# A hybrid decoder block in two phases: the depthwise convolution as Toeplitz matmuls over a time-major copy

## The chip, the cores and the metric

The kernel runs on the 8 NeuronCores of one Trainium2 chip. Each core takes 4096 of the 32768 positions (two whole sequences of 2048) and all of the weights, and no core talks to another. The metric is the device time of the slowest core, in microseconds. The kernel before was timed three times: 1846.40, 1847.46 and 1851.43 us, median 1847.46 us.

## The reference, cut to what matters

One layer: a pre-norm, one combined input projection, a convolution branch and a gated-linear-attention (GLA) branch, a gated merge, an output projection, a residual and a final norm.

```python
h = rms_norm(x, norm_g)                                  # x: (16, 2048, 1024) float32
c_val, c_gate, c_z, q, k, v, g_lr, g_r, m_conv, m_gla = split(h @ w_in)
# convolution branch
u = c_val * sigmoid(c_gate)                              # GLU, 1024 channels
u = causal_depthwise_conv(u, conv_w) + conv_b            # 31 taps over positions, one filter per channel
u = silu(layer_norm(u, ln_g, ln_b)) * silu(c_z)          # the norm runs over the 1024 channels
y_conv = u @ w_conv_out
# GLA branch: 4 heads, dk 128, dv 256, per-channel decay a_t from g_lr
#   S_t = diag(a_t) S_{t-1} + k_t^T v_t,  o_t = q_t S_t  (computed by chunks)
y_gla = (rms_norm(o) * silu(g_r)) @ w_gla_out
y = sigmoid(m_conv) * y_conv + sigmoid(m_gla) * y_gla
out = rms_norm(x + y @ w_out, final_g)
```

The convolution reads the 30 positions before each position, so a block of 32 positions depends on itself and on the block of 32 before it, and on nothing else. The layer norm needs the convolution of all 1024 channels before it can be applied to one.

## The kernel before, in words

A core works through 8 tiles of 512 positions (`T`). A scheduler class `Sched` takes the operations in the order in which the Python code calls them, appends each to the program of its engine (PE, ACT, DVE, POOL, SP), and derives the semaphore waits from the buffers that the operations read and write. So each engine runs its operations strictly in the order of the code, and SP issues nearly all DMAs in that order too.

**Weights.** The weights come as 96 units of 128 x 1024 float32 in DRAM (a unit holds 128 output channels, or a quarter of a 512-wide block). GpSimd's DMA queue casts each unit once to bfloat16 in a DRAM scratch `w_b` (`issue_casts`, L269). `unit`/`units` take the units in a fixed order in every tile, and `ensure` (L295, on SP) keeps a ring `wn` of 18 units in SBUF filled ahead of TensorE. Every tile loads all 96 units again.

**A tile** (`tile`) runs on TensorE in this order. `glu`: 16 units, per 128 channels a gate and a value projection of 8 matmuls each (L325), a tanh on ACT, and one VectorE operation that writes `u`. V projection (`wide_tm`, L545). Convolution: `glu` has stored `u` to a DRAM scratch `usc`; `shift` (L407) reads it back four times with offsets of one position, so that 32 channels x 4 offsets fill the 128 partitions of `u4`; `conv_mm` (L416) does 32 matmuls per 128 channels, 32 output columns of the array each, four of them side by side, with diagonal tap blocks from a weight unit. `conv_stat` (L435) sums the channels and their squares with matmuls against ones, `conv_rstd` and `ln` normalise. Then q and k (`qk`, L325), the GLA gate `r` (L545), the GLA steps with the `c_z` and `m_conv` projections as fillers between them, the three projections per channel group `g_wco`, `g_mg`, `g_wgo` with `pre_elem` and `pre_pe` of the next tile (load, norm and TensorE transposes of x into `hT`, L370) between them, and the output projection `wout` (L686) with the final norm.

**The first tile** has a special place: its projections wait for casts that are still running, since the order of units is the same in every tile and all 96 are used in it.

What the change and the prediction touch: `issue_casts`, `ensure`, `unit`, `pre_load`, `pre_elem`, `pre_pe`, `glu`, `shift`, `conv_mm`, `conv_stat`, `conv_rstd`, `ln`, `wide_tm`, `gate_in`, `gate_z`, `tile`, and the lines that start the first tile.

## Time and profile before

| | |
|---|---|
| median of 3 timed runs | 1847.46 us |
| profiled execution: span of its slowest core (core 2) | 1856.7 us |
| the 8 cores of that execution | 1835.5 to 1856.7 us |
| TensorE matmuls busy | 1501.1 us (81%) |
| VectorE / ScalarE / GpSimd busy | 656.8 / 666.6 / 400.8 us |
| DMA moved | 324.53 MB, mean 175 GB/s |
| mean granted TensorE clock, both dies | 0.932 and 0.933 |

The page of the profile is of one execution and gives its span from the first to the last instruction; the time of that same execution outside its span is not listed, and the span lies 9.2 us over the median of the timed runs. In the page's slices each digit is a tenth of busy time in a fortieth of the span (46.4 us). The engines are out of step at the beginning: seven of the forty slices hold little TensorE work, and the DMA row is full there. From then on the picture repeats with the tile.

### The profile page before, as it was taken

How to read it: one execution, taken by the hardware profiler on the slowest of the kernel's cores; microseconds unless marked ns; L12 is line 12 of the kernel's file. 1: busy time of each engine (PE TensorE's matmuls, PEld its weight loads, DVE VectorE, ACT ScalarE, POOL GpSimd, SP SyncE). 2: the span in 40 equal slices, each digit the busy share in tenths (PEclk: the TensorE clock that was granted, in tenths of full speed). 3: DMA queues.
4: the chain of work that ended last, by engine and by line, in shares of the span. 5: the costliest groups of instructions: out<-in, count | busy, mean ns of one | idle time of the engine just before them, and what ended most of it. 6: DMA issues, size and time to landing. Idle time of an engine off the chain costs nothing.

```text
span 1856.7 us, 29222 instructions; the slowest of 8 cores (1835.5 to 1856.7 us)
## 1 busy us (share of the span) xinstructions
PE 1501.1 (81%) x9440; PEld 716.2 (39%) x9440; DVE 656.8 (35%) x1032; ACT 666.6 (36%) x1160; POOL 400.8 (22%) x618
## 2 busy tenths in 40 slices
PE   0434102998999989998999899998999899989996
PEld 0111001444445434543444344443454344434442
DVE  1202000443434343434254334434343434343533
ACT  1201001453255334533354325533453345433531
POOL 0202000322132222222042213222322222220412
PEclk9867556999999999999999999999999999999998
DMA  6989998654875468554946496557755594649451
GB/s 111 150 145 156 107 115 148 206 195 145 214 201 187 154 196 234 157 193 130 268 144 217 117 234 208 177 155 222 200 183 174 169 252 144 202 136 267 151 173 54
DMA packets 172627, 324.53 MB, mean 175 GB/s; under 512 B 19648, under 2 KB 60736, under 8 KB 171712
## 3 DMA queue, kind: packets, MB, share of 16 engines
q1 hardware_dynamic: 171072, 297.37, 54.9%
q0 software_dynamic: 1408, 25.30, 12.3%
q8 instruction: 81, 1.33, 0.3%
q14 instruction: 66, 0.54, 0.1%
HBM read 322.20 MB, written 50.86 MB: 201 GB/s over the span
## 4 chain that ended last, share of the span: by engine, by line
PE 66%; SPq 8%; DVE 6%; issue 6%; DMA 6%; ACT 4%; POOL 3%; another core or an unknown queue 3%; DVEq 0%; POOLq 0%; ACTq 0%
PE ps_pb L325 28%; PE ps_pb L335 12%; PE ps_pb L545 11%; PE ps_pb L416 6%; PE ps_pb L686 4%; SPq L407 4%; SPq L295 3%; DMA usc<-sb_u 2%; DMA w_b<-w 2%; DMA sb_xa<-x 2%; DVE sb_big L469 2%; DVE sb_big L635 2%; ACT sb_HP L671 1%; SPq L400 1%
## 5 line engine op out<-in xcount | busy, mean ns | idle before, releaser
L325 PE MATMUL ps_pb<-sb_hT,sb_wn 128*128 128x512 bf16 x3072 | 708.4, 387 | 86.2 <-DMA sb_wn<-w_b 45.1
L325 PEld LDWEIGHTS ps_pb<-sb_hT,sb_wn 128*128 128x128 bf16 x3072 | 302.1, 99 | 455.2 <-issue 123.9
L416 PE MATMUL ps_pb<-sb_big,sb_wn 128*32 128x512 bf16 x2048 | 130.5, 394 | 146.6 <-DMA sb_wn<-w_b 128.6
L335 PE MATMUL ps_pb<-sb_big,sb_wn 128*128 128x512 bf16 x1024 | 237.3, 379 | 10.5 <-DVE sb_big L635 10.5
L545 PE MATMUL ps_pb<-sb_wn,sb_hT 128*128 128x512 bf16 x1024 | 226.6, 382 | 9.9 <-DVE sb_u L395 9.9
L455 POOL TENSOR_TENSOR sb_U<-sb_U,sb_FP 128x512 f32<-128x512 f32 x64 | 90.2, 1439 | 394.8 <-DVE sb_FP L441 394.8
L545 PEld LDWEIGHTS ps_pb<-sb_wn,sb_hT 128*128 128x128 bf16 x1024 | 100.7, 98 | 133.2 <-issue 14.2
L335 PEld LDWEIGHTS ps_pb<-sb_big,sb_wn 128*128 128x128 bf16 x1024 | 98.1, 98 | 124.7 <-issue 14.2
L416 PEld LDWEIGHTS ps_pb<-sb_big,sb_wn 128*32 128x32 bf16 x2048 | 60.6, 99 | 207.2 <-issue 166.2
L429 DVE CAST sb_HP<-sb_U 128x512 bf16<-128x512 f32 x64 | 27.4, 427 | 282.2 <-ACT sb_U L421 282.2
L819 POOL TENSOR_TENSOR sb_yb<-sb_FP 128x512 bf16<-128x512 f32 x64 | 81.0, 1265 | 208.2 <-DVE sb_FP L816 208.2
L421 ACT ACTIVATE sb_U<-ps_pb,sb_pp 128x512 f32<-128x512 f32 x64 | 44.0, 687 | 216.4 <-PE ps_pb L416 216.3
L572 POOL TENSOR_SCALAR sb_Rbf<-sb_Tst,sb_gar 128x256 bf16<-128x256 f32 x128 | 65.8, 531 | 251.5 <-DVE sb_Tst L616 251.5
L686 PE MATMUL ps_pb<-sb_wn,sb_yb 128*128 128x512 bf16 x512 | 112.9, 379 | 2.3 <-issue 2.3
L390 ACT ACTIVATE sb_FP<-ps_pb 128x512 f32<-128x512 f32 x64 | 38.2, 598 | 201.2 <-PE ps_pb L325 193.0
L395 DVE SCALAR_TENSOR_TENSOR sb_u<-sb_FP,ps_pb 128x512 bf16<-128x512 f32 x64 | 44.0, 688 | 184.7 <-POOL sb_u L393 87.3
L809 ACT ACTIVATE sb_FP<-ps_pb 128x512 f32<-128x512 f32 x64 | 38.3, 598 | 184.5 <-PE ps_pb L325 157.7
L635 DVE SCALAR_TENSOR_TENSOR sb_big<-ps_pb,sb_sso,sb_sgr 128x256 bf16<-128x256 f32 x128 | 61.9, 484 | 87.3 <-POOL sb_sso L630 76.9
L361 DVE SCALAR_TENSOR_TENSOR sb_hb<-sb_xa,sb_ssx,sb_Gn 128x1024 bf16<-128x1024 f32 x32 | 41.1, 1285 | 138.4 <-POOL sb_ssx L358 138.4
L398 POOL COPY sb_halo<-sb_u 128x30 bf16<-128x30 bf16 x64 | 49.4, 771 | 138.0 <-DVE sb_u L395 138.0
L686 PEld LDWEIGHTS ps_pb<-sb_wn,sb_yb 128*128 128x128 bf16 x512 | 49.6, 98 | 64.3 <-issue 5.6
L816 DVE SCALAR_TENSOR_TENSOR sb_FP<-sb_FP,ps_pb 128x512 f32<-128x512 f32 x64 | 43.9, 686 | 80.5 <-PE ps_pb L335 79.4
(90 smaller groups left out, 1477.2 us busy)
## 6 DMA issues: line engine op xcount, KB each, us to landing
sb_wn<-w_b SPq DMA_DIRECT2D x768, 256.0 KB, 4.1
sb_big<-usc SPq DMA_DIRECT2D x256, 135.0 KB, 5.8
w_b<-w POOLq DMA_DIRECT2D x17, 1024.0 KB, 54.4
sb_xa<-x SPq DMA_DIRECT2D x32, 512.0 KB, 4.6
sb_U<-x SPq DMA_DIRECT2D x32, 512.0 KB, 4.9
out<-sb_U SPq DMA_DIRECT2D x32, 512.0 KB, 6.6
usc<-sb_u SPq DMA_DIRECT2D x64, 136.0 KB, 6.9
w_b<-w POOLq DMA_DIRECT2D x14, 512.0 KB, 32.1
```

The source lines that it names most:

```text
L295: S.op("sp", lambda e, slot=slot, uid=uid: e.dma_start(out=wn[:, slot, :], in_=w_b[uid]), reads=[B["w_b"][uid]], writes=[B["wn"][slot]], d ...
L325: S.op("pe", lambda e, bi=bi, kc=kc, wap=wap: e.matmul(pb[bi][:], lhsT=wap[:, kc * 128:(kc + 1) * 128], rhs=hT[:, hbuf, kc, :], start=(kc ...
L335: S.op("pe", lambda e, bi=bi, kc=kc, wap=wap: e.matmul(pb[bi][:], lhsT=wap[:, kc * 128:(kc + 1) * 128], rhs=src[:, kc, :], start=(kc == 0) ...
L398: S.op("pool", lambda e, ub=ub, c=c: e.tensor_copy(out=halo[:, c, 0:30], in_=u[:, ub, 512:542]), reads=[B["u"][ub]], writes=[B["halo"][c]])
L407: S.op("sp", lambda e, c=c, g=g, src=src: e.dma_start(out=u4[32 * g:32 * g + 32, c, :, 0:540], in_=src), reads=[B["usc"][ub]], writes=[B[" ...
L416: S.op("pe", lambda e, cbk=cbk, j=j, b=b, c=c, wap=wap: e.matmul(pb[cbk][32 * b:32 * b + 32, :], lhsT=wap[:, b * 256 + j * 32:b * 256 + j ...
L455: S.op("pool", lambda e, c=c: e.tensor_tensor(out=U1[:, c, :], in0=U1[:, c, :], in1=FP[:, MU, :], op=ALU.subtract), reads=[B["U1"][c], B[" ...
L545: S.op("pe", lambda e, bi=bi, kc=kc, s=s, wap=wap: e.matmul(pb[bi][:], lhsT=hT[:, hbuf, kc, s * 128:(s + 1) * 128], rhs=wap[:, (kc % 2) * ...
L572: S.op("pool", lambda e, p=p, h=h, s=s: e.tensor_scalar(out=Rbf[:, p, h, :], in0=Tst[:, h, :], scalar1=gar[:, h, s:s + 1], scalar2=1.0, op ...
L635: S.op("dve", lambda e, h=h, ob=ob, oc=oc: e.scalar_tensor_tensor(out=on[:, p, h * 256:(h + 1) * 256], in0=pb[ob][:, oc:oc + 256], scalar= ...
L686: S.op("pe", lambda e: e.matmul(pb[bi][:], lhsT=yb[:, kc, s * 128:(s + 1) * 128], rhs=wap[:, (kc % 2) * 512:(kc % 2) * 512 + 512], start=( ...
L819: S.op("pool", lambda e, c=c, t1=t1, g2=g2: e.tensor_tensor(out=yb[:, c, :], in0=FP[:, t1, :], in1=FP[:, g2, :], op=ALU.add), reads=[B["FP ...
```

## The change: what it does

The order of the work is cut in two.

**Phase 1** runs over all 8 tiles before anything else. It loads and normalises x and keeps the transposed `hT` of all 8 tiles in SBUF (tiles 2 to 7 are also written to DRAM, `h_dump`, and read back in phase 2 by `h_load`). The 16 GLU weight units are cast straight into the SBUF ring by GpSimd's DMA queue (`load_first`) and stay there. Channel groups 0 to 2 go tile by tile (with `pre_elem` and `pre_pe` of the next tile between them), groups 3 to 7 group by group with the 8 tiles inside.

**The convolution** is done per 128 channels for all 4096 positions at once. After `glu` a VectorE `transpose` (32 x 32 blocks) writes `u` into `uT`: partition = 32 x (channel block) + position within a block of 32, free axes = sequence, block of 32 positions, channel. It is written as the transpose emits it, contiguous. For each of the 32 channels of a block, `conv_bank` takes a 128 x 128 block-diagonal Toeplitz matrix (4 channel blocks x 32 x 32, current block and block before) as weights and streams 128 columns of `uT` (2 sequences x 64 blocks) with a step of 32 elements. The Toeplitz matrices are built by VectorE copies (`expand`) from `taps`, which the host packs. ACT copies each PSUM bank to `cstg`, a second VectorE transpose (its source read with a step) brings the result back to channel-major, and SP stores it to a DRAM scratch `uc_d` in float32; phase 2 loads it into `U1`.

**Phase 2** runs the rest per tile, without GLU and convolution: V, r, q and k, GLA, the projections, `wout`. 72 units per tile are streamed. The channel sums of the layer norm are formed by adds on GpSimd and VectorE during the tile before (`stat_c`), split into a high and a low bfloat16 half, and summed over partitions by 4 matmuls (`stat_fin`).

**Casts** of the 72 remaining units are single-unit DMAs that are paced: `cast(1, [ub])` reads a buffer that the GLU step wrote. 6 stand in the first part of phase 1, 40 in the second, 26 in the first tile of phase 2. SBUF regions are used twice, by layers; the class `Buf` carries the waits over.

```diff
+        def load_first(uid):
+            S.op("pool", lambda e: e.dma_start(out=wn[:, uid, :], in_=w_f[uid]), writes=[B["wn"][uid]],
+                 dma_sem=newsem("wf%d" % uid))
...
+        def cast(n=1, after=()):
+            for _ in range(n):
+                m = cast_pos[0]
+                if m >= N2:
+                    return
+                S.op("pool", lambda e, m=m: e.dma_start(out=w_b[m], in_=w_f[N1 + m]),
+                     reads=list(after), writes=[B["w_b"][m]], dma_sem=newsem("cn%d" % m))
+                cast_pos[0] += 1
...
         def glu(t, c):
...
+            S.op("dve", lambda e: e.scalar_tensor_tensor(
+                out=u[:, k, :], in0=th[:, k, :], scalar=1.0, in1=pb[bv][:], op0=ALU.add, op1=ALU.mult),
+                reads=[PB[bv], B["th"][k]], writes=[B["u"][k]])
+            S.op("dve", lambda e: e.transpose(
+                out=uT[:, sl, sq_, j0:j0 + 16, :],
+                in_=u[:, k, :].rearrange("p (j c) -> p j c", j=16)),
+                reads=[B["u"][k]], writes=[B["uT"][sl]])
+            return B["u"][k]
...
+        def conv_bank(c, b):
+            n = c * 4 + b // 2
+            if b % 2 == 0:
+                expand(n + 1)
+            sl, k = c % 4, n % 2
+            bi = next_pbank()
+            for q in range(4):
+                for pz in range(2):
+                    S.op("pe", lambda e, q=q, pz=pz: e.matmul(
+                        pb[bi][:, q * 128:(q + 1) * 128].rearrange("p (s j) -> p s j", s=2),
+                        lhsT=TZ[:, k, (b % 2) * 4 + q, pz, :], rhs=uT[:, sl, :, 1 - pz:65 - pz, 4 * b + q],
+                        start=(pz == 0), stop=(pz == 1)),
+                        reads=B["TZ"][4 * k:4 * k + 4] + [B["uT"][sl]], writes=[PB[bi]])
+            S.op("act", lambda e: e.activation(
+                out=cstg[:, c % 2, 4 * b:4 * b + 4, :].rearrange("p a b -> p (a b)"), in_=pb[bi][:],
+                func=AF.Copy, scale=0.5), reads=[PB[bi]], writes=[B["cstg"][c % 2]])
...
+        def conv_out(n):
...
+                S.op("dve", lambda e, c=c, t=t, r=r: e.transpose(
+                    out=ucv[:, r, :].rearrange("p (j c) -> p j c", j=16),
+                    in_=cstg[:, c % 2, :, 16 * t:16 * t + 16].rearrange("p c j -> p j c")),
+                    reads=[B["cstg"][c % 2]], writes=[B["ucv"][r]])
+                S.op("sp", lambda e, c=c, t=t, r=r: e.dma_start(out=uc_d[t, c], in_=ucv[:, r, :]),
+                     reads=[B["ucv"][r]], writes=[B["uc"][t][c]], dma_sem=uc_sems[r])
...
+            def in_v(i):
                 if t == 0:
+                    conv_bank(7, i)
+                    cast(1, [B["vT"][i % 4]])
+                    if i % 2 == 1:
+                        conv_out(1)
+                        u1_load(0, i // 2)
+                elif i < 4:
+                    store(t - 1, i)
...
+        for t in range(n_tiles):
+            nx = t + 1 < n_tiles
+            for c in range(NA):
+                glu(t, c)
...
+            if t >= 2:
+                cast(1)
...
+        todo = [(0, 1), (2, 3), (4,), (5,), (6,)]
+        ensure(NR)
+        for c in range(NA, 8):
+            banks = [(cc, b) for cc in todo[c - NA] for b in range(8)]
+            per = len(banks) // 8
+            for t in range(n_tiles):
+                ub = glu(t, c)
+                for cc, b in banks[per * t:per * t + per]:
+                    conv_bank(cc, b)
+                conv_out(2)
+                cast(1, [ub])
...
+            ensure(2 * c + 2 + NR)
         for t in range(n_tiles):
             tile(t)
```

**TensorE's order**, first the kernel before, from the start of its program: L370 transposes x, L484 and L495 are the decay gate, L325 the GLU, L545 the V projection, L416 and L435 the convolution and its sums.

```order
L370 MATMUL ps_pb<-sb_identb,sb_hb 128x128 x32
L484 MATMUL ps_pb<-sb_hT,sb_wglr 32x512 x8
L495 MATMUL ps_pb<-sb_glr,sb_gw 128x512 x4
L325 MATMUL ps_pb<-sb_hT,sb_wn 128x512 x128
L545 MATMUL ps_pb<-sb_wn,sb_hT 128x512 x64
L416 MATMUL ps_pb<-sb_big,sb_wn 32x512 x64
L435 MATMUL ps_pb<-sb_HP,sb_onesb 32x512 x8
```

Now, TensorE at the passage from the first to the second part of phase 1: L459 transposes x, L420 is the GLU (`hTx` and `hT` hold the tiles' normalised inputs), L525 the convolution.

```order
L420 MATMUL ps_pb<-sb_hTx,sb_wn 128x512 x16
L459 MATMUL ps_pb<-sb_identb,sb_hb 128x128 x16
L420 MATMUL ps_pb<-sb_hTx,sb_wn 128x512 x48
L420 MATMUL ps_pb<-sb_hT_62,sb_wn 128x512 x16
L525 MATMUL ps_pb<-sb_uT,sb_TZ 128x128 x16
```

The GLU of a tile no longer stands as one block of 128 matmuls ahead of V; it is spread over phase 1, with 16 (later 8) convolution matmuls of 128 columns between two GLU steps.

**GpSimd's order** at the last casts, in the kernel before: L269 is a cast, L393 and L398 copy the convolution's halo, L455 belongs to the layer norm and L572 to the GLA, all of the first tile.

```order
L269 DMA w_b<-w 16x16384
L393 COPY sb_u<-sb_halo 128x30
L398 COPY sb_halo<-sb_u 128x30
L269 DMA w_b<-w 32x16384 x13
L269 DMA w_b<-w 16x16384
L455 TENSOR_TENSOR sb_U<-sb_U,sb_FP 128x512 x4
L572 TENSOR_SCALAR sb_Rbf<-sb_Tst,sb_gar 128x256 x4
```

Now, from the last channel group of phase 1 into the first tile of phase 2: L345 is a cast, L335 a load of taps, L565 and L568 add up the channels for the layer norm.

```order
L345 DMA w_b<-w 16x8192 x8
L335 DMA sb_taps<-tz 128x2048
L345 DMA w_b<-w 16x8192 x10
L883 MEMSET sb_Tst 128x1024
L884 MEMSET sb_tail 128x4
L345 DMA w_b<-w 16x8192 x8
L725 TENSOR_SCALAR sb_Rbf<-sb_Tst,sb_gar 128x256 x4
L345 DMA w_b<-w 16x8192 x2
L565 TENSOR_TENSOR sb_acc<-sb_U_77 128x512
```

The last 54 units were handed over in 14 DMAs at one point; now each unit is a DMA of its own, behind a step of TensorE's, down to the q and k projections of the first tile.

**SP's order** in the kernel before, at the start: L346 loads x, L295 weights, L400 and L407 are the convolution's trip through DRAM.

```order
L346 DMA sb_xa<-x 128x1024 x4
L295 DMA sb_wn<-w_b 128x1024 x19
L400 DMA usc<-sb_u 128x544
L295 DMA sb_wn<-w_b 128x1024 x2
L400 DMA usc<-sb_u 128x544
L407 DMA sb_big<-usc 32x4x540 x4
```

Now, from the first to the second part of phase 1: L315 loads x, L469 writes `hT` out, L389 loads weights, L551 stores the convolution's output.

```order
L315 DMA sb_xa<-x 128x1024 x4
L469 DMA h_d<-sb_hTx 128x4096 x2
L389 DMA sb_wn<-w_b 128x1024 x2
L551 DMA uc_d<-sb_ucv 128x512 x10
L389 DMA sb_wn<-w_b 128x1024 x8
L551 DMA uc_d<-sb_ucv 128x512 x16
```

In phase 1 SP issues no streamed weights between the GLU steps any more; it carries x, `hT` and the convolution's results, and begins to fill the ring for phase 2.

## Rows read from the trace of the kernel before

**Rows 1.** The page's 40 slices: busy tenths, granted clock, DMA.
```profile
PE   0434102998999989998999899998999899989996
PEclk9867556999999999999999999999999999999998
DMA  6989998654875468554946496557755594649451
```

**Rows 2.** Windows of 50 us: engines' busy time, granted clock, DMA share, GB/s.
```profile
core 2: us, PE busy (x) PEld busy (x) DVE busy (x) ACT busy (x) POOL busy (x), PEclk, DMA share, GB/s
100.00:150.00 50.00, 25.99 (x96) 10.27 (x96) 2.58 (x4) 2.39 (x4) 2.42 (x6) 0.73 0.92 149
250.00:300.00 50.00, 0.00 (x0) 0.00 (x0) 0.00 (x0) 0.00 (x0) 0.00 (x0) 0.50 0.97 109
1000.00:1050.00 50.00, 49.35 (x259) 23.04 (x258) 17.51 (x23) 19.48 (x28) 13.09 (x16) 1.00 0.51 152
```

**Rows 3.** Waits in 0 to 330 us: waiter <- releaser: total, times, longest.
```profile
PE ps_pb L416 <- DMA sb_wn<-w_b: 128.6, 3, 87.7
PE ps_pb L370 <- DVE sb_hb L361: 53.6, 4, 39.4
PE ps_pb L325 <- DMA sb_wn<-w_b: 45.1, 3, 25.4
```

**Rows 4.** Chain that ended last, in order of time: start, us, what.
```profile
495.61 13.81 PE ps_pb L545 x64
...
1683.88 13.81 PE ps_pb L545 x64
```

**Rows 5.** Timeline of TensorE, tile 3: start, us, instruction, idle before.
```profile
892.34 13.98 PE L545 MATMUL ps_pb<-sb_wn,sb_hT 128*128 128x512 bf16 x64
907.06 3.64 PE L416 MATMUL ps_pb<-sb_big,sb_wn 128*32 128x512 bf16 x64 [0.74 <-issue]
...
928.05 13.97 PE L325 MATMUL ps_pb<-sb_hT,sb_wn 128*128 128x512 bf16 x64 [0.23 <-issue]
...
1009.64 0.61 PE L370 MATMUL ps_pb<-sb_identb,sb_hb 128*128 128x128 bf16 x8
1010.09 1.89 PE L335 MATMUL ps_pb<-sb_big,sb_wn 128*128 128x512 bf16 x8
```

**Rows 6.** DMA queues in 200 to 250 us: packets, MB, share of 16 engines.
```profile
q0 software_dynamic: 248, 5.37, 97.3%
q1 hardware_dynamic: 248, 0.24, 3.0%
```

**Rows 7.** DMA issues in 150 to 200 us: count, KB each, median us to landing.
```profile
sb_wn<-w_b SPq DMA_DIRECT2D x4, 256.0 KB, 98.1
usc<-sb_u SPq DMA_DIRECT2D x3, 136.0 KB, 83.7
```

**Rows 8.** DMA queue and weight loads in one tile, 1090 to 1288 us.
```profile
q1 hardware_dynamic: 21508, 37.20, 64.0%
...
sb_wn<-w_b SPq DMA_DIRECT2D x96, 256.0 KB, 3.9
```

**Rows 9.** Timeline of the start: first x, first transposes.
```profile
34.15 1.28 ACT L352 ACT_TABLE_LOAD   x1 [34.15 <-DMA sb_xa<-x]
...
39.36 1.01 PE L370 MATMUL ps_pb<-sb_identb,sb_hb 128*128 128x128 bf16 x8 [39.36 <-DVE sb_hb L361]
```

**Rows 10.** Groups by line: busy, mean ns of one, idle before and releaser.
```profile
L395 DVE SCALAR_TENSOR_TENSOR sb_u<-sb_FP,ps_pb 128x512 bf16<-128x512 f32 x64 | 44.0, 688 | 184.7 <-POOL sb_u L393 87.3 <-PE ps_pb L325 81.9 <-ACT sb_FP L390 11.8
L429 DVE CAST sb_HP<-sb_U 128x512 bf16<-128x512 f32 x64 | 27.4, 427 | 282.2 <-ACT sb_U L421 282.2
L679 DVE SCALAR_TENSOR_TENSOR sb_U<-sb_U,sb_ssx,sb_Gf 128x1024 f32<-128x1024 f32 x32 | 41.1, 1285 | 79.1 <-POOL sb_ssx L676 79.1
L421 ACT ACTIVATE sb_U<-ps_pb,sb_pp 128x512 f32<-128x512 f32 x64 | 44.0, 687 | 216.4 <-PE ps_pb L416 216.3
```

More of the change, by code:

```diff
@@ L70, in add @@
                 deps[k] = tok[2]
+        for b in list(reads) + list(writes):
+            assert not b.dead, b.name
+            if b.olds:
+                b.take()
         for b in reads:
@@ L713, in wout @@
                 add(bi, 0, s)
+            if more:
+                stat_fin()
             sl = units(t, U_WO(1), 4)
@@ L769, in tile @@
-            wide_tm(t, U_GR(1), sgr, B["sgr"], AF.Silu, False)
+                if t == 0:
+                    cast(1, [B["qs"][h] if h < 4 else B["ks"][h - 4]])
+                    if h == 0:
+                        stat_c(7)
+                        stat_split()
+                    if h == 2:
+                        stat_fin()
+            if t == 0:
+                cast(N2)
+                for c in range(8):
+                    ln(c)
+            if t >= 1 and more:
+                h_load(t + 1)
@@ L821, in g_wgo @@
                      reads=[B["FP"][t1], B["FP"][g2]], writes=[B["yb"][c]])
+            if more:
+                for c in range(8):
+                    u1_load(t + 1, c)
             for c in range(8):
```

715 lines of the change are left out of this document (401 added, 314 removed).

## The prediction, made before the changed kernel was run

> **What bounds the kernel now.** I read the page's slices first. The granted clock and the DMA row say that there are two kernels in one span: up to slice 7 (325 us) TensorE is mostly idle, its clock falls from its high level to the low one, and DMA is full; from there on TensorE is at eight or nine tenths and DMA at five to seven [rows 1]. The 50 us windows put numbers to it: at 250 to 300 us no engine does anything, the clock stands at 0.50 and DMA at 0.97; in the middle of a tile TensorE is busy 49.35 of 50 us at 1.00 with DMA at 0.51 [rows 2]. So the steady tile is TensorE's, and the beginning is DMA's. The waits up to 330 us name it: TensorE waits 128.6 and 45.1 us for weights, and 53.6 us for the first x [rows 3].
>
> The weights wait because they are being cast. At 200 to 250 us the cast queue q0 holds the 16 engines for 97.3% and moves 5.37 MB; a unit is 0.262 MB in bfloat16, so 20.5 units in 48.65 us, **2.37 us per unit**, and 228 us for 96. The hardware queue q1 gets 248 packets against q0's 248, and they carry 0.24 MB against 5.37 MB [rows 6]: the two queues are served packet by packet in turn, and a cast's packet is some 20 times as large. A transfer that needs many small packets crawls while casts are queued; weights landed after 98.1 us and `usc` stores after 83.7 us [rows 7], against 3.9 us for weights in a steady tile [rows 8].
>
> The chain gives the period: V begins at 495.61 us in tile 1 and at 1683.88 us in tile 7, so 198.0 us per tile [rows 4]. Eight of them are 1584 us; the other 273 us of the span are the start.
>
> **The change, part by part.**
>
> *Phase 2's tile.* A 512-column matmul is 13.81/64 = 0.216 us [rows 4]. GLU leaves the tile: 128 x 0.216 = 27.6 us. Convolution with its sums stands between V's end (892.50 + 13.81 = 906.3; the 0.74 idle before 907.06 says the same) and q at 928.05: 21.7 us. A group of 8 transposes takes 1010.09 - 1009.64 = 0.45 us, 56 ns each [rows 5]; four groups leave: 1.8 us. `stat_fin` adds 4 x 0.216 = 0.9. The tile becomes 198.0 - 27.6 - 21.7 - 1.8 + 0.9 = 147.8 us. The last tile, from V's start to the end, is 1856.7 - 1683.88 = 172.8 now and 151.1 without the convolution. Phase 2: 7 x 147.8 + 151.1 = 1186, plus the last channel group's convolution in the first tile, 64 x 0.056 = 3.6: **1189 us**.
>
> What hides the rest of the tile: 72 units, h, `U1`, x and the output are 26.2 MB. A steady tile moved 37.20 MB in 0.64 x 198 = 126.7 us of DMA, 294 GB/s [rows 8]; so 89 of 147.8 us. The layer norm's adds go to GpSimd, ACT and VectorE, whose load per tile hardly changes. `stat_fin` is a new wait of TensorE's, with half of `wout` queued behind it; its sums are finished some 14 us earlier (half of `wout`'s 64 matmuls and `g_wgo(7)`), so nothing; without that cover four VectorE operations of 0.69 us, 2.8 us per tile, 19 us in all.
>
> *Phase 1 on TensorE.* 64 GLU steps x 16 x 0.216 = 221 us; transposes of tiles 1 to 7, 224 x 0.056 = 12.6; 448 convolution matmuls of 128 columns. The nearest row is the transposes, 128 columns and a fresh weight load each, 56 ns: 25 us. Start: x landed at 34.15 us behind four constants, and the first transposes ran at 39.36 [rows 9]; now x is the first DMA, with six single casts (6 x 2.37 = 14 us) beside it; I take the first GLU matmul at 29 us (bounds 20 and 45). Phase 1 ends at 29 + 259 = 288 us. **TensorE alone: 288 + 1189 = 1477 us.**
>
> The strided reads have no row. Below, 56 ns contiguous is the floor, so nothing is gained; above, I let each column cost four, that is a 512-column matmul, 0.216 us: 512 x 0.16 = 82 us. I take 0, since the row of the same shape is nearest and since DMA (below) covers it; without that cover 82 us are paid.
>
> *VectorE in phase 1.* Per GLU step in its densest part: one 0.688 us operation, one transpose into `uT`, four quarter-partition copies, two transposes back. No row has a transpose; bounds for 512 elements are the cast's 427 ns and the 1285 ns of 1024 elements [rows 10]. With 0.69 each and copies of 0.35: 4.2 us against TensorE's 3.45 + 16 x 0.056 = 4.35. With the upper ends 0.69 + 3 x 1.29 + 4 x 0.43 = 6.3: 16 steps x 1.9 = 31 us over TensorE, again covered by DMA. ACT gets two 687 ns evictions [rows 10] beside the tanh of each step: free.
>
> *DMA until the last cast has landed.* This is what I expect to decide. Casts: 72 x 2.37 = 171 us. Direct casts of 16 GLU units and 8 tap loads (two units each): 32 x between 1.78 us (512 KB of float32 at 294 GB/s) and 2.37: 57 to 76, I take 67. At 294 GB/s: x 16.8 MB, `hT` out 6.3, convolution results out 16.8, constants 1.9, 42 weight units (24 used by the end of q and k, 18 ahead) 11.0, `U1` 2.1: 54.9 MB, 187 us. Sum 425 us; begun at 2, the last cast can't land much before 427 us. TensorE alone would stand at the end of q and k at 288 + 3.6 + 24 x 1.73 = 333. The difference is 94 us; a ring of 18 units lets TensorE run up to 31 us on, so 63 to 94. I take **78 us**, paid as waits in phase 1's second part (on VectorE's ring of four result buffers, then on PSUM banks) and in the first tile (on weights and on `stat_fin`, whose data go out to DRAM and back). The pacing of the casts can't remove it; it moves the wait.
>
> Sum: 1477 + 78 = 1555 us of span. The span of before lies 9 us over the median of the timed runs, so 1555 - 9 = **1546 us**.
>
> **A page that speaks against it.** The Trainium skill, SBUF — State Buffer, Door 1: The DMA port swizzle, says that SBUF works in 16-byte lines and that each access that crosses to a new line pays a penalty, so a step is free up to 8 bfloat16 elements. Here the step is 32, every column is a new line. No row of before has a strided moving operand, and the page gives no size for the penalty; it is the third rival below.
>
> **The rivals.**
> 1. *DMA hides.* The casts fit in the gaps, as q1's does in a steady tile (64% [rows 8]). For it: the casts are paced by TensorE, and the 2.37 us come from casts of four units; single ones may run beside the hardware queue. Against: shares of 97.3 and 3.0% [rows 6] add up to one engine set, not more. 1477 + 8 for a less than perfect start - 9 = 1476 us. Chance 0.20.
> 2. *Casts starve the hardware queue.* One packet for one packet [rows 6]: while casts are queued, the last channel group's results need 84 us to be stored [rows 7] and as much to come back, and TensorE's `stat_fin` in the first tile stands behind both, with 40 matmuls of k queued behind it. Against: the casts wait for TensorE's steps, so the queue drains when it stalls, which limits it to a part of that; I set 60 us on top: 1606 us. Chance 0.17.
> 3. *Strided reads bind.* With DMA hidden and each column at four, 1477 + 82 + 8 - 9 = 1558 us; TensorE would be busy with L525 where my forecast has it waiting. Chance 0.06.
> 4. *Slower than before: VectorE's transposes.* If a 32 x 32 block transpose with a stepped source ran several times slower than a copy, VectorE would set phase 1's second part. To reach 1847 us that part must grow by 300 us over my 163 + 78, to 541 us for 40 steps, 13.5 us each; less 0.69 and some 1 us of copies, and with 2.25 transposes a step (40 + 50 over 40), 5.2 us per transpose. That is seven times a 688 ns operation. Against: no VectorE row of 512 elements is over 1.3 us. Chance 0.03.
>
> **How the numbers follow.** My forecast, 1546 us, has 0.54; its own range is 1515 to 1585 us (direct casts 57 to 76, the ring's 31 us, the start's 20 to 45). Rival 3 falls into it. To leave out no more than 2 in 10 the range reaches to rival 1 below and past rival 2 above: 1475 to 1630 us. 0.3% (5.5 us) is about what a measurement of this kernel can tell from no change; all cases but the fourth are faster by far more: 0.96 faster, 0.01 within, 0.03 slower.
>
> **What would show it.** Phase 2: V to V 148 us in tiles 2 to 7; if 155 or more, a new wait (look at `stat_fin` and the first V matmuls). Phase 1: L525 at 56 ns per matmul says that the stride is free; 100 or more that it is not. L494 and L547 near 0.7 us. q0 at 2.4 us per cast, DMA share at 0.95 or more from 50 us until the last cast, which lands near 425 us. TensorE's waits before then should add up to some 80 us, its clock at the low level after them; if DMA's share is 0.8 there, rival 1 is right; if `stat_fin` (L591) alone waits over 50 us, rival 2. The forecast is wrong if phase 1 ends before 300 us, or if a steady tile of phase 2 differs from 148 us by more than 4.

## The result, and the profile after

The changed kernel takes 1692.12 us (median of 4 runs, 1690.82 to 1707.69) against 1849.45 for the kernel before on the same chip: a ratio of 0.9164, interval 0.912 to 0.9207. The forecast was 1546 us with a range of 1475 to 1630; the sign is right, the time is 146 us over it and outside the range. Some medians below hold an execution in a slower state, with a lower granted clock on the cores of one die; the ratios leave those out, so kernels are compared by ratio, and 0.001 of ratio is 1.85 us.

The profiled execution spans 1689.2 us on core 4, where the prediction had 1555. By stages (each bound is read from the chain of waits or the timeline; V of a tile is counted from its first matmul):

| stage | predicted us | measured us |
|---|---|---|
| first GLU matmul | 29 | 29.24 |
| phase 1, first part, to its end | 125 | 171.4 |
| phase 1, second part | 163 | 243.7 |
| tile 0 of phase 2, V to V | 151.4 | 208.7 |
| tiles 1 to 6, V to V | 147.8 | 150.3 |
| last tile, from its V to the end | 151.1 | 163.6 |
| DMA term, set on top | 78 | no place of its own |

The page's slices of the changed kernel, which answer to [rows 1]:

```profile
PE   3687999999926989998999999899989989998995
PEclk9899999999958999998999999999999989999998
DMA  7698266555995646654564556456455646645441
```

The idle start is gone, and one gap is left, in the twelfth slice (465 to 507 us): TensorE 2, clock 5, DMA 9. That is tile 0. Three stretches of core 4 in numbers, against [rows 2]: the first part, the second part, and the beginning of tile 0.

```profile
core 4: us, PE busy (x) PEld busy (x) DVE busy (x) ACT busy (x) POOL busy (x), PEclk, DMA share, GB/s
0.00:175.00 175.00, 120.03 (x656) 58.89 (x656) 73.39 (x88) 82.88 (x124) 44.95 (x95) 0.91 0.75 186
175.00:415.00 240.00, 236.86 (x1084) 113.48 (x1084) 133.66 (x244) 57.36 (x97) 25.51 (x47) 0.98 0.55 124
415.00:525.00 110.00, 63.93 (x285) 29.24 (x284) 59.22 (x74) 40.25 (x53) 36.16 (x47) 0.79 0.92 187
```

In the second part TensorE is busy 236.86 of 240 us and DMA has 45% to spare. That is the opposite of the forecast, in which DMA held this part. The chain that ended last shows with what TensorE is busy there; then the trip of the last channel group through DRAM in tile 0, and the period of the steady tiles [rows 4]:

```profile
160.94 13.99 PE ps_pb L420 x64
```

```profile
189.84 3.46 PE ps_pb L420 x16
193.30 3.46 PE ps_pb L525 x16
```

```profile
443.17 9.13 DMA uc_d<-sb_ucv
453.55 21.57 DMA uc_d<-sb_ucv
479.56 12.93 DMA sb_U<-uc_d
```

```profile
785.43 24.08 PE ps_pb L697 x104
935.21 24.28 PE ps_pb L697 x104
```

A GLU step of 16 matmuls of 512 columns takes 3.46 us, and so do 16 convolution matmuls of 128 columns: **0.217 us each, four times the 56 ns that I took from the transposes.** (The second part begins with the last of the four GLU steps at 160.94, so at 171.4.)

The rows of L697 with 104 matmuls give the period, but each begins with the 25th matmul of its V. V itself begins here, in tile 0 and in tile 1:

```profile
415.10 1.89 PE L697 MATMUL ps_pb<-sb_wn,sb_hT 128*128 128x512 bf16 x8
623.81 3.62 PE L697 MATMUL ps_pb<-sb_wn,sb_hT 128*128 128x512 bf16 x16
```

So tile 0 takes 208.7 us, 57 more than forecast. The expectations below put it at 67, counted to the row at 633.76. V of tile 7 begins at 1525.61, so the last tile is 12.5 us over: 4.4 of them are a wait of V's matmuls (L697) for the adds of the `wout` before (L849), which in the kernel before stood ahead of the GLU and so outside this term.

TensorE's waits up to 180 us and from there to 640 us, which answer to [rows 3]:

```profile
PE ps_pb L459 <- DVE sb_hb L450: 36.4, 13, 16.6
PE ps_pb L420 <- ACT sb_hTx L462: 11.3, 6, 2.0
```

```profile
PE ps_pb L591 <- DVE sb_hl L581: 33.3, 1, 33.3
PE ps_pb L754 <- DVE sb_atm L741: 11.3, 2, 10.3
```

20.3 us of the first row (16.6 the longest) stand before the first GLU matmul: that is the start, which the forecast has. Weights, which stood first before, are not in the list. L591 is `stat_fin` in tile 0, at the end of the trip shown above.

Groups of instructions and the DMA queues in 177 to 415 us, which answer to [rows 10] and [rows 6], and the hardware queue in one steady tile [rows 8]:

```profile
L547 DVE STREAM_TRANSPOSE sb_ucv<-sb_cstg 128x512 f32<-128x512 f32 x48 | 48.2, 1042 | 8.5 <-ACT sb_cstg L530 8.0
L510 DVE COPY sb_TZ<-sb_taps 32x512 bf16<-32x512 bf16 x115 | 31.6, 275 | 1.2
L494 DVE STREAM_TRANSPOSE sb_uT<-sb_u 128x512 bf16<-128x512 bf16 x39 | 27.7, 711 | 4.5 <-DVE sb_u L491 0.5
```

```profile
q0 software_dynamic: 2112, 13.37, 35.3%
q1 hardware_dynamic: 8928, 16.26, 19.7%
```

```profile
q1 hardware_dynamic: 12842, 26.33, 55.2%
```

The two queues together hold the engines for 55.0% of the second part; stores of results land after 3.5 us there.

### The profile page after: what moved, and what is told of

Same layout as the page of the kernel before. It is cut to its first block, busy times and chain, and to the rows that moved or that the text cites. A ratio compares the mean times of both kernels' runs of the same rounds, so it can differ in the third digit from the quotient of the medians.

```text
span 1689.2 us, 24588 instructions; the slowest of 8 cores (1674.8 to 1689.2 us)
## 1 busy us (share of the span) xinstructions
PE 1486.7 (88%) x7424; PEld 706.4 (42%) x7424; DVE 811.4 (48%) x1296; ACT 670.9 (40%) x1181; POOL 452.3 (27%) x611
## 4 chain that ended last, share of the span: by engine, by line
PE 67%; DVE 10%; issue 7%; DMA 5%; ACT 5%; POOL 4%; SPq 0%; DVEq 0%; POOLq 0%; ACTq 0%
PE ps_pb L420 31%; PE ps_pb L433 12%; PE ps_pb L697 11%; PE ps_pb L525 6%; PE ps_pb L842 2%; DMA sb_xa<-x 2%; DMA uc_d<-sb_ucv 2%; ACT sb_HP L827 2%; DVE sb_aconv L623 2%; DVE sb_on L788 2%; DVE sb_Xr L849 1%; DVE sb_hb L450 1%; POOL sb_sso L783 1%; POOL sb_ssx L832 1%; PE ps_pb L754 1%
## 5 line engine op out<-in xcount | busy, mean ns | idle before, releaser
L420 PE MATMUL ps_pb<-sb_hT,sb_wn 128*128 128x512 bf16 x2304 | 531.0, 384 | 3.6 <-ACT sb_hT L462 3.6
L420 PEld LDWEIGHTS ps_pb<-sb_hT,sb_wn 128*128 128x128 bf16 x2304 | 226.3, 99 | 267.2 <-issue 16.7
L697 PE MATMUL ps_pb<-sb_wn,sb_hT 128*128 128x512 bf16 x1024 | 240.6, 396 | 28.0 <-DVE sb_Xr L849 28.0
L420 PE MATMUL ps_pb<-sb_hTx,sb_wn 128*128 128x512 bf16 x768 | 183.5, 396 | 11.5 <-ACT sb_hTx L462 11.3
L697 PEld LDWEIGHTS ps_pb<-sb_wn,sb_hT 128*128 128x128 bf16 x1024 | 102.5, 101 | 163.5 <-issue 54.3
L842 PE MATMUL ps_pb<-sb_wn,sb_yb 128*128 128x512 bf16 x512 | 116.7, 382 | 17.8 <-POOL sb_yb L980 15.5
L433 PE MATMUL ps_pb<-sb_aconv,sb_wn 128*128 128x512 bf16 x512 | 120.9, 379 | 9.8 <-DVE sb_on L788 9.8
L420 PEld LDWEIGHTS ps_pb<-sb_hTx,sb_wn 128*128 128x128 bf16 x768 | 78.0, 102 | 107.9 <-issue 26.8
L525 PE MATMUL ps_pb<-sb_uT,sb_TZ 128*128 128x128 bf16 x512 | 118.9, 393 | 2.9 <-DVE sb_TZ L510 2.9
L491 DVE SCALAR_TENSOR_TENSOR sb_u<-sb_th,ps_pb 128x512 bf16<-128x512 f32 x64 | 44.0, 687 | 160.6 <-PE ps_pb L420 140.1
L433 PE MATMUL ps_pb<-sb_agla,sb_wn 128*128 128x512 bf16 x512 | 119.6, 379 | 0.0
L345 POOL DMA_DIRECT2D w_b<-w x72 | 37.7, 524 | 271.0 <-DVE sb_u L491 227.7
L788 DVE SCALAR_TENSOR_TENSOR sb_on<-ps_pb,sb_sso,sb_sgr 128x256 bf16<-128x256 f32 x128 | 61.9, 484 | 86.7 <-POOL sb_sso L783 76.7
L842 PEld LDWEIGHTS ps_pb<-sb_wn,sb_yb 128*128 128x128 bf16 x512 | 49.5, 98 | 82.6 <-issue 26.5
L525 PEld LDWEIGHTS ps_pb<-sb_uT,sb_TZ 128*128 128x128 bf16 x512 | 57.2, 112 | 57.0 <-issue 3.4
```

Of the source, the lines that this page charges most:

```text
L420: S.op("pe", lambda e, bi=bi, kc=kc, wap=wap: e.matmul(pb[bi][:], lhsT=wap[:, kc * 128:(kc + 1) * 128], rhs=hap[:, kc, :], start=(kc == 0) ...
L433: S.op("pe", lambda e, bi=bi, kc=kc, wap=wap: e.matmul(pb[bi][:], lhsT=wap[:, kc * 128:(kc + 1) * 128], rhs=src[:, kc, :], start=(kc == 0) ...
L491: S.op("dve", lambda e: e.scalar_tensor_tensor(out=u[:, k, :], in0=th[:, k, :], scalar=1.0, in1=pb[bv][:], op0=ALU.add, op1=ALU.mult), rea ...
L525: S.op("pe", lambda e, q=q, pz=pz: e.matmul(pb[bi][:, q * 128:(q + 1) * 128].rearrange("p (s j) -> p s j", s=2), lhsT=TZ[:, k, (b % 2) * 4 ...
L697: S.op("pe", lambda e, bi=bi, kc=kc, s=s, wap=wap: e.matmul(pb[bi][:], lhsT=hap[:, kc, s * 128:(s + 1) * 128], rhs=wap[:, (kc % 2) * 512:( ...
L788: S.op("dve", lambda e, h=h, ob=ob, oc=oc: e.scalar_tensor_tensor(out=on[:, p, h * 256:(h + 1) * 256], in0=pb[ob][:, oc:oc + 256], scalar= ...
```

## The experiments

For most kernels three times are enough to place a gain: the first convolution matmul, the first V of tile 0, and the first V of tile 1, each on the slowest core of its run (two cores for the pairs). The ratio is to the kernel before.

| kernel | ratio | first conv. | V tile 0 (second part) | V tile 1 (tile 0) |
|---|---|---|---|---|
| changed | 0.9164 | 177.8 | 415.1 (237.3) | 623.8 (208.7) |
| channel by channel | 0.9021 | 187.0 | 397.2 (210.1) | 609.0 (211.8) |
| pairs, core 1 / core 2 | 0.8916 | 180.2 / 176.0 | 373.9 (193.8) / 355.2 (179.1) | 583.8 (209.8) / 560.0 (204.8) |
| cleared start | 0.9048 | 160.2 | 397.2 (236.9) | 609.4 (212.2) |
| group 7 before tile 0 | 0.9165 | 174.7 | 425.3 (250.6) | 627.2 (201.9) |
| two casts per step, late | 0.9113 | 177.3 | 427.8 (250.5) | 621.3 (193.4) |
| the same, casts freed | 0.9124 | 178.1 | 428.3 (250.2) | 613.9 (185.5) |
| casts spread | 0.9019 | 173.4 | 416.4 (243.0) | 605.2 (188.8) |
| parts together | 0.8654 | 161.9 | 376.4 (214.4) | 557.6 (181.2) |

**1. Which step costs what.** Only the address that TensorE reads is changed.

```diff
+            step = {0: 1, 1: 2, 2: 4, 3: 8, 4: 16, 5: 32}.get(c)
+                mv = flat[:, 0:128 * step].rearrange("p (a b) -> p a b", b=step)[:, :, 0]
+            elif c == 6:
+                mv = flat[:, 0:4096].rearrange("p (a b) -> p a b", b=64)[:, :, 0:2]
-                        lhsT=..., rhs=uT[:, sl, :, 1 - pz:65 - pz, 4 * b + q],
+                        lhsT=..., rhs=mv if mv is not None else uT[...],
```

> The changed kernel, with the convolution's matmuls reading other addresses of the time-major copy: channel group 0 reads 128 adjacent elements, groups 1 to 5 read 128 elements with a step of 2, 4, 8, 16 and 32, group 6 reads pairs of adjacent elements, a pair every 64, and group 7 is unchanged. The output of the convolution is not the reference's. Same weights, same 128 columns, same PSUM regions. Theory A (each column that lies in a new line of SBUF costs more): about 56 ns per matmul for step 1, 217 ns for step 32 and for the unchanged group; pairs at half of the excess, about 137 ns. By the Trainium skill (SBUF - State Buffer, Door 1: The DMA port swizzle) the price begins past a step of 8. Theory B (the 217 ns come from the weight load of each matmul, or from writing a quarter of a PSUM bank): 217 ns in every group.

Timeline of core 7, the convolution's groups in order: step 1, 2, 4, 8, then (8 matmuls at a time) 16, 32, pairs, unchanged.

```profile
189.17 1.06 PE L533 MATMUL ps_pb<-sb_uT,sb_TZ 128*128 128x128 bf16 x16
206.60 1.07 PE L533 MATMUL ps_pb<-sb_uT,sb_TZ 128*128 128x128 bf16 x16
228.08 2.02 PE L533 MATMUL ps_pb<-sb_uT,sb_TZ 128*128 128x128 bf16 x16
264.78 3.79 PE L533 MATMUL ps_pb<-sb_uT,sb_TZ 128*128 128x128 bf16 x16
298.39 2.02 PE L533 MATMUL ps_pb<-sb_uT,sb_TZ 128*128 128x128 bf16 x8
340.29 1.89 PE L533 MATMUL ps_pb<-sb_uT,sb_TZ 128*128 128x128 bf16 x8
377.55 1.05 PE L533 MATMUL ps_pb<-sb_uT,sb_TZ 128*128 128x128 bf16 x8
408.33 1.90 PE L533 MATMUL ps_pb<-sb_uT,sb_TZ 128*128 128x128 bf16 x8
```

Each row has a modelled end of 0.16 us (of the changed kernel 16 take 3.64 and 8 take 1.90 us, so 8 take 1.74). Less that, one matmul takes 56 and 57 ns at steps 1 and 2, 116 at 4, 227 at 8, 232 at 16, 217 at 32, and 111 for pairs. Theory B falls: weights and PSUM regions were the same, and the price changed with the address alone. Theory A stands in kind; pairs cost less than its 137 ns. One number fits all rows within 7%: 1.7 ns for each stretch of 8 adjacent elements (16 bytes) that is touched, if that is more than the columns cost. 128 columns touch 16, 32, 64 and 128 such stretches at steps 1, 2, 4 and 8, and 64 as pairs. By these prices the matmuls of the second part are 32 us cheaper; 8.5 us come back as TensorE's waits for the Toeplitz matrices (`TZ`), and the second part of core 7 is 24 us shorter (213.1 for 237.3): what the stride costs stands on TensorE's path. The whole kernel ran 1678 us, in one execution.

The Trainium skill (SBUF — State Buffer, Door 1: The DMA port swizzle) says that SBUF works in lines of 16 bytes and that a step is free up to 8 bfloat16 elements. The line fits these rows; the limit does not: here step 4 already doubles the matmul and step 8 pays the full price.

**2. Adjacent reads, VectorE writes with a step.**

```diff
-        uT = sb("uT", [128, 4, 2, 65, 32], BF16, ...)
+        uT = sb("uT", [128, 4, 32, 2, 65], BF16, ...)
-                out=uT[:, sl, sq_, j0:j0 + 16, :],
+                out=uT[:, sl, :, sq_, j0:j0 + 16].rearrange("p c j -> p j c"),
-                        rhs=uT[:, sl, :, 1 - pz:65 - pz, 4 * b + q],
+                        rhs=uT[:, sl, 4 * b + q, :, 1 - pz:65 - pz],
```

> The changed kernel with the time-major copy laid out channel by channel: VectorE's transpose now writes with a step, and TensorE reads two runs of 64 adjacent elements per matmul. Theory A (the stride costs 0.16 us for each of 512 matmuls, all on TensorE's path): L525 at about 56 ns, 72 us less in phase 1's second part and 10 less in tile 0, so 1605 to 1625 us against 1692. Rival 1 (VectorE pays instead): the transpose at L494 grows from 711 ns to 1.3 us or more, VectorE becomes the bound of phase 1's second part, and less than half of the 82 us is gained: over 1650 us. Rival 2 (DMA is the next bound right behind TensorE, as the prediction had it): L525 at 56 ns, but TensorE waits for weights and results in their place, 1660 to 1692 us.

0.9021 (0.8994 to 0.9048), 1672 us: 26 us less, neither theory A's 72 to 82 nor nothing; rival 1. TensorE's matmul is down to 57 ns (8 in 0.62 us, less the 0.16), and the transpose at L494 costs 2420 ns instead of 711. VectorE's transpose from 175 to 420 us, and TensorE's longest wait for VectorE:

```profile
L494 DVE STREAM_TRANSPOSE sb_uT<-sb_u 128x512 bf16<-128x512 bf16 x42 | 101.6, 2420 | 4.8 <-DVE sb_u L491 0.5
```

```profile
PE ps_pb L525 <- DVE sb_TZ L510: 28.4, 17, 8.6
```

**3. Pairs: neither pays.** The copy as [channel pair, sequence, block, 2]: VectorE writes two adjacent elements, TensorE reads with a step of 2.

```diff
+        uT = sb("uT", [128, 4, 16, 2, 65, 2], BF16, ...)
+                out=uT[:, sl, :, sq_, j0:j0 + 16, :].rearrange("p h j l -> p j h l"),
+                        rhs=uT[:, sl, (4 * b + q) // 2, :, 1 - pz:65 - pz, (4 * b + q) % 2],
```

> The changed kernel with the time-major copy in pairs of channels: address = channel pair, sequence, block, channel within the pair. VectorE's transpose writes two adjacent elements at a time, TensorE reads with a step of 2. From the run with other steps (step 1: 1.22 us per 16 matmuls, step 2: 1.23) TensorE's price is that of adjacent elements, so L525 about 56 ns. Theory A2 (VectorE pays per line that it writes to, TensorE per line that it reads): L494 between 711 ns and the 2420 ns that it took with every element in another line, about 1.5 us; VectorE stays under TensorE's 4.35 us per GLU step, so phase 1's second part gains more than with the channel-by-channel copy, 50 to 72 us, and the time is 1630 to 1650 us. Rival (tile 0 gives it back): phase 1 ends 60 us earlier, but the wait at L591 in tile 0 grows by 10 to 40 us, since the last casts and results are behind DMA; 1655 to 1680 us.

0.8916 (0.8852 to 0.8979), 1650 us. TensorE's matmuls at full clock (core 2), and VectorE's group on core 1:

```profile
180.45 1.12 PE L525 MATMUL ps_pb<-sb_uT,sb_TZ 128*128 128x128 bf16 x16
```

```profile
L494 DVE STREAM_TRANSPOSE sb_uT<-sb_u 128x512 bf16<-128x512 bf16 x64 | 45.6, 713 | 7.1 <-DVE sb_u L491 0.5
```

60 ns for a matmul, and 713 ns for the transpose: VectorE pays nothing for pairs, less than I expected. The second part is 58 us shorter on core 2 and 44 on core 1. The difference of the two goes with the granted clock, 0.95 against 0.79 from 175 to 300 us with TensorE busy for most of both:

```profile
core 2: us, PE busy (x) PEld busy (x) DVE busy (x) ACT busy (x) POOL busy (x), PEclk, DMA share, GB/s
175.00:300.00 125.00, 110.52 (x746) 60.79 (x747) 90.87 (x173) 40.05 (x67) 16.15 (x30) 0.95 0.81 169
```

```profile
core 1: us, PE busy (x) PEld busy (x) DVE busy (x) ACT busy (x) POOL busy (x), PEclk, DMA share, GB/s
175.00:300.00 125.00, 113.89 (x652) 58.82 (x651) 82.07 (x155) 35.52 (x60) 13.94 (x25) 0.79 0.71 150
```

Tile 0 should be 10 us shorter too and is not (204.8 to 209.8): its L591 wait grew from 33.3 to 43.0 us on core 1 and to 39.5 on core 2. So the rival is right for tile 0 in kind (it expected 10 to 40 us more there), and theory A2 for the second part.

**4. The start.** In the first part's round of 8 tiles the bias is loaded at tile 2 and used at tile 6 (both were at tile 1); the taps (from tile 4) and the six casts (one at each of tiles 2 to 7) are all issued at tile 6.

```diff
-            if t == 1:
-                bias_setup()
+            if t == 2:
+                bias_load()
+            if t == 6:
+                bias_setup()
-            if t == 4:
...
-            if t >= 2:
-                cast(1)
+            if t == 6:
+                load_taps(0)
+                load_taps(1)
+                cast(6)
```

> The changed kernel with the start cleared: the bias load waits no longer in front of ACT (issued at GLU step 2, used at step 6), and the tap loads and six casts of phase 1's first part are issued at its step 6 rather than from step 2 on. Theory C (phase 1's first part is 45 us late because transfers that are not yet needed stand in front of x and the bias): the 11 us that ACT waits for the bias and the 16 us that VectorE waits for x go, 11 to 27 us less, 1665 to 1681 us. Rival D (the first part is bound by the serial chain of norm, transposes and PSUM copies of the next tile, ACT and VectorE between two GLU steps): the waits move to that chain, less than 8 us gained.

0.9048 (0.903 to 0.9066): 21 us. The first convolution matmul comes 17.6 us earlier. Theory C is right, in the middle of its range: behind the first GLU matmul TensorE's wait for the norm falls from 16.1 to 2.4 us. Of what remains of the first part's 46 us, 15.1 are TensorE's waits for ACT's PSUM copies, a link of rival D's chain; the rest was not separated.

> The kernel with the cleared start, and in phase 1's first part x is normalised one tile earlier, so that ACT's and VectorE's norm of a tile is finished a whole tile before TensorE transposes it. Theory D (TensorE's wait at L459 for the norm, 22 us in the kernel with the cleared start, is the length of that chain): the wait falls to 5 us or less and the time by 12 to 20 us against that kernel, to 1656 to 1664 us. Rival (x arrives late: DMA at 0.8 to 0.95 in 75 to 150 us): the wait stays within 5 us of 22.

0.9044 (0.901 to 0.9078), within the interval of the kernel without it: a miss. Of the 22.3 us that TensorE waits for the norm with the cleared start, 20 stand before the first GLU matmul and 2.4 behind it, so there was next to nothing to gain; I had read the sum and not where it lies.

**5. What holds tile 0.** First the place of the last group's convolution (`conv_bank(7, b)` and `conv_out(1)` eight times ahead of the tiles).

> The changed kernel with the convolution of the last channel group run before tile 0 of phase 2 rather than between its V steps; its results are brought back two per V step. Theory E (tile 0 is 67 us longer than the others because the last group's results make a trip through DRAM in front of the layer norm's sums, at L591): the wait of 33 us at L591 goes, 20 to 33 us less. Rival F (tile 0 is held by DMA, which is at a share of 0.9 there with casts and weights): the wait at L591 turns into waits for weights, at most 8 us gained. The convolution's own 13.9 us only move from tile 0 to phase 1.

0.9165 (0.9148 to 0.9182), no change. The wait at L591 is 35.4 us: handing the results over earlier does not bring them back earlier. Theory E falls, and F's waits for weights do not appear either. Then the casts, `cast(2 if c >= 5 else 1, [ub])`:

> The changed kernel with two casts per GLU step in the last three channel groups of phase 1, so that two casts rather than 26 are left for tile 0 of phase 2. Theory F (the 33 us that TensorE waits at L591 in tile 0 come from DMA: casts, U1, results and weights at a share of 0.9 to 1.0 from 425 to 500 us): the wait falls to 10 us or less, phase 1's second part is no longer since its DMA share is 0.5 to 0.65; 20 to 33 us less, 1659 to 1672 us. Rival (the layer norm's chain of adds on GpSimd and VectorE sets L591): the wait stays above 25 us, less than 8 us gained.

0.9113 (0.9061 to 0.9165): about 9 us, which the two intervals do not separate from nothing. The wait at L591 falls to 10.9 us, as theory F says, and tile 0 by 15, but the second part grows by 13 (the 20 us in the next expectation are counted to a later matmul of V). VectorE's waits there name a suspect: each cast declares that it reads `u`, so the next write of `u` waits until the cast has landed.

```profile
DVE sb_u L491 <- DMA w_b<-w: 50.5, 16, 6.6
```

So the same kernel with that declared read taken over by a one-column memset:

```diff
+        def gate(b):
+            S.op("pool", lambda e: e.memset(tick[:], 0.0), reads=[b], writes=[B["tick"]])
-                cast(2 if c >= 5 else 1, [ub])
+                gate(ub)
+                cast(2 if c >= 5 else 1)
```

> The kernel with two casts per GLU step in the last three channel groups, with one edit: a cast no longer declares that it reads the GLU step's buffer u; a one-column memset on GpSimd's queue ahead of it does, so the casts start as before, but the next write of u need not wait until they have landed. In the kernel without this edit VectorE waits 50.5 us for casts (16 times, L491) in phase 1's second part and 20 us of what tile 0 gains are lost there. Theory W (those 20 us come from the declared read, not from DMA's share of 1.0): VectorE's waits for casts go to 0, V of tile 0 is as early as in the changed kernel (about 415 us), L591's wait stays near 11 us: 1660 to 1672 us. Rival F2 (DMA itself is full in 300 to 425 us): VectorE or TensorE waits as long for stores and taps, 1678 to 1690 us.

0.9124 (0.9086 to 0.9163): theory W falls. VectorE no longer waits for casts, and waits for stores instead (27.3 us, 9.8 before this edit), and V of tile 0 is still 13 us later than in the changed kernel. The cast queue from 300 to 425 us, in the changed kernel and in this one:

```profile
q0 software_dynamic: 1062, 7.44, 38.9%
```

```profile
q0 software_dynamic: 1609, 11.90, 83.2%
```

38.9% of 125 us for 7.44 MB is 1.71 us per unit of 0.262 MB; 83.2% for 11.90 MB is 2.29. **A cast costs more of the engines when casts stand in line.** The changed kernel shows it too, in tile 0 (415 to 525 us), where the engines are at 0.92 and casts that are handed over one by one overlap:

```profile
q0 software_dynamic: 864, 7.08, 50.3%
```

That is 2.05 us per unit. With the load spread, `cast(1 + t % 2, [ub])` from the start of the second part:

> The changed kernel with 60 casts instead of 40 in phase 1's second part, one and two per GLU step by turns from its start, so that 6 are left for tile 0. Against two per step in the last 24 steps (DMA share 1.0 in 300 to 400 us, L591's wait from 33 to 11 us, TensorE's waits and V of tile 0 later by 20 us) the load is even, about 0.8. Theory F: the wait at L591 falls to 11 us or less without new waits in phase 1's second part, 15 to 22 us less, 1670 to 1677 us. Rival (every cast that is moved is paid where it goes, since stores and loads of taps are served packet by packet with it): as before, less than 10 us.

0.9019 (0.9 to 0.9038): 27 us, more than I expected. L591 waits 12.1 us and the second part grows by 6 where the late casts cost 13. Last, the sums themselves moved (`stat_c(7)`, `stat_split`, `stat_fin` and `ln` behind the first eight GLA fillers, m_conv before c_z):

> The changed kernel with the layer norm's sums of tile 0 (adds of the last channel group, split, the four matmuls at L591, ln) moved from the middle of q and k to behind the first half of the GLA steps; to have work in front of them the m_conv projections come before the c_z projections in every tile. No transfer and no cast is moved. Theory T (in tile 0 TensorE waits 33 us at L591 because the last group's results come back late, with 5 units of k and the GLA steps queued behind it that need nothing of them): the wait falls under 8 us and 20 to 30 us are gained, 1662 to 1672 us. Rival F (DMA is the bound of tile 0, and taking the wait away uncovers waits for weights): TensorE waits for w_b or wn instead, less than 10 us gained.

0.9077 (0.9046 to 0.9109): 16 us, but not in tile 0, which takes 208.9 us; theory T falls. The steady tiles are 1.8 us shorter each: with m_conv first, TensorE's waits at L754 and L433 fall by 12 us over six of them. In tile 0 L591 waits 2.6 us, and others take its place; only 8.7 us of them are rival F's waits for weights, the longer ones are for ACT:

```profile
PE ps_pb L797 <- ACT sb_kts L745: 14.1, 1, 14.1
PE ps_pb L420 <- ACT sb_sgr L706: 12.0, 3, 7.7
PE ps_pb L420 <- DMA sb_wn<-w_b: 8.7, 2, 7.2
```

**6. The price of queued casts**, `cast(46)` ahead of the second part:

> The changed kernel with the 46 casts from the start of phase 1's second part on handed over at one point instead of one per GLU step, on the start of that part. The prediction's price (2.37 us per unit when casts are queued, and one packet of the hardware queue for one packet of the casts): q0 at over 0.9 of the engines for about 109 us, stores of the convolution's results landing after 60 us or more, VectorE waiting for its ring of four result buffers. Rival (the price paced, 1.65 us per unit, holds queued too): the casts take 76 us and the results land within 20 us. Either way tile 0 has no casts beyond 20.

No ratio for this kernel; cores 0 to 3 of the profiled execution span 1736 to 1747 us, against 1675 to 1689 for the changed kernel. Core 2, its queue from 180 to 270 us, and the longest waits of TensorE and VectorE:

```profile
q0 software_dynamic: 1189, 9.73, 97.5%
```

```profile
PE ps_pb L525 <- DVE sb_TZ L510: 86.4, 2, 83.6
DVE sb_u L491 <- DMA w_b<-w: 92.0, 1, 92.0
```

97.5% of 90 us for 9.73 MB: 2.36 us per unit, the prediction's 2.37, with next to nothing else moving (the hardware queue holds 2.2%). What stalls is not the stores, as I expected: none is issued before 286 us, so their price was not tried. VectorE's next write of `u` waits 92 us, until the single cast that declared that it reads `u` has come through behind the 46, and the Toeplitz copies (L510), which TensorE waits for, stand behind that write in VectorE's order.

**7. The steady tile.** The sums of L565 and L568 on VectorE instead of GpSimd.

> The changed kernel with the layer norm's channel sums (L565, L568) added on VectorE rather than on GpSimd. Steady tiles take 150.3 us where 147.8 were forecast; TensorE waits 2.1 us per tile at L842 for yb from GpSimd (L980, 1508 ns each, behind those adds). Theory P (GpSimd's load of adds is what makes the steady tile longer): the wait at L842 goes, 1.5 to 2.2 us per tile, 10 to 15 us less. Rival (VectorE is as late with seven more adds): other waits for VectorE grow as much, within 4 us of the changed kernel.

0.9042 (0.9021 to 0.9062): 23 us, more than expected. V to V is 148.2 us where it was 150.3:

```profile
778.10 24.29 PE ps_pb L697 x104
1074.58 24.29 PE ps_pb L697 x104
```

L842's wait fell by 0.9 us a tile only (2.1 to 1.3). The rest goes with the granted clock, 0.99 to 1.00 in five of six tiles against 0.96 to 0.99; why it is higher no run shows, and theory P explains less than half.

**8. The parts together**: pairs, cleared start, late sums, spread casts, sums on VectorE.

> The parts together: pairs in the time-major copy, the cleared start, the late layer-norm sums of tile 0, 60 casts in phase 1's second part, the channel sums on VectorE. If the gains add up (42 to 60 us of the pairs, 16 of the start, 20 to 30 of the late sums, up to 10 of the steady tiles; the spread casts and the late sums take the same wait) the time is 1580 to 1615 us. Rival (with the stride and the waits gone, DMA is the bound up to the end of tile 0: 72 casts and the results' trip): over 1625 us, with DMA at 0.95 or more from 200 us on.

**0.8654 (0.8638 to 0.8669), 1602.5 us: by ratio 94 us less than the changed kernel, the fastest version.** One by one the five gains are 133 us by ratio; together they give 94, inside the range of the expectation. The steady tile takes 146.8 us. From 150 to 420 us VectorE waits for DMA, whose share is 0.84 to 0.92:

```profile
DVE sb_ucv L549 <- DMA uc_d<-sb_ucv: 39.7, 17, 9.5
DVE sb_u L493 <- DMA w_b<-w: 38.2, 17, 4.1
```

With the casts freed of the declared read as above:

> The five parts together, with the casts freed of the declared read in the same way. In the kernel without this edit VectorE waits 38 us for casts and 40 us for stores in 150 to 420 us, TensorE 37 us for VectorE. Theory W: the 38 us go and TensorE's waits with them, 15 to 35 us less: 1565 to 1588 us. Rival F2 (DMA at 0.9 holds phase 1's second part): the waits for stores grow by as much, less than 8 us gained, 1595 to 1605 us.

0.8671 (0.8654 to 0.8688), the same. The waits for casts are gone, those for stores are 74.1 us instead of 39.7: rival F2. With the stride away, DMA holds this part, at a share of 0.9.

## Why the prediction was wrong, step by step

- **The step that failed: the strided reads**, "I take 0, since the row of the same shape is nearest and since DMA (below) covers it; without that cover 82 us are paid". The upper bound was exact (0.217 us against 0.216), and so was the condition: there was no cover, since DMA stood at 0.55 in that part. 448 of the 512 matmuls cost 72 us in the second part, 64 cost 10 in tile 0. Changing the address alone moved the price (experiment 1), and the pairs give back 44 to 58 of the 72. The prediction's own sign for this, "100 or more that it is not", is what came. The transpose was the nearest row by shape and not by access: it reads its 128 columns side by side.
- **The DMA term** failed by its place, and its size with it. It counted 425 us of DMA up to the last cast, at 2.37 us per cast; the three windows above add up to 364 (175 at 0.75, 240 at 0.55, 110 at 0.92), since a cast takes 1.65 to 1.7 us in the second part and 2.05 in tile 0. In the second part they run in gaps: TensorE idles 3 of its 240 us. What DMA costs stands at the two ends, about 18 us in the first part (the cleared start) and 21 to 22 at L591 (the runs that take casts out of tile 0): some 40 of the 78. The term was set on the sum of all stages, as if DMA that is slow in one stage could hide TensorE's work in another. "The pacing of the casts can't remove it; it moves the wait" is what the late casts showed.
- **Rival 3** had the right mechanism at 0.06 and the wrong sum, since it let DMA hide everywhere. **Rival 2** was right in kind: L591 alone waits 33 us (I had set 50 as its mark), behind the trip of the last results, which takes 49 us on the chain where I had 84 for each way.
- **Phase 1's first part** was priced by TensorE alone: 46 us more. The trace shows 30 us of TensorE's waits after the start, 16.1 at L459 for the norm and 13.6 for ACT's copies out of PSUM, with the bias load in front of ACT and x at a DMA share of 1.0 at 125 to 150 us; the other 16 go with a granted clock of 0.80 to 0.97 from 25 to 175 us. The cleared start gets 18 back.
- **Tile 0** is 57 us longer than forecast: 10 of stride, 33 at L591, and 10 at L754, behind the 11.3 us of the layer norm on VectorE that L591 releases (L608). The other 4 were not separated; the granted clock is 0.50 to 0.78 in those waits and just behind them (450 to 525 us).
- **The last tile** was read from V to the end in the kernel before, 12.5 us too short: 4.4 are the wait that now falls behind V's start; the rest was not followed up.
- **Right**: the start (29.24 us), the steady tile within 2.5 us, `stat_fin` free in tiles 1 to 7, VectorE's prices (711 and 1042 ns for the transposes, 275 for a copy, against 0.69 us and 0.35 in the sum) so that rival 4 never came near; with them VectorE's densest step is 4.58 us for the 4.2 in the sum, more than the 4.35 that TensorE would take there without the stride. The hardware queue moves 26.33 MB in a steady tile, forecast 26.2.

The sum of the measured terms: 1477 + 82 (stride) + 46 (first part) + 9 (second part, rest) + 47 (tile 0, rest) + 15 (six tiles at 2.5 us) + 13 (last tile) = 1689 us, the span. It has to come out, since the rests are differences to the measured stages; what the experiments confirm are the stride, the start and L591. The span forecast, 1555, is off by 134 and not by the 212 us of these terms only because the 78 us of DMA stood in it: that is luck. The other 12 us of the 146 are the 9 us that I took off the span to get the time. They did not come back: the timed median lies 3 us over the span.

## What to carry to other kernels

A cover has to stand in the same stage: before a cost is put at nothing because a resource is full, read that resource's share in the very stretch where the cost falls. A bound that has no row is paid until a row of the same access pattern, not of the same shape, says otherwise. And when a layout change moves a stride from one engine to another, look for the grouping at which neither pays: pairs took the stride from TensorE without giving it to VectorE.
